# Second MLP of a two-block network: five down chunks as seven quadrant products

**Trace summary.** The page is one execution under the profiler, slowest core; times in us unless marked ns, Lnnn a source line. Parts: engine busy times, 40 slices in busy tenths (PEclk is TensorE's granted clock), DMA queues, the critical chain, the costliest instruction groups (busy, mean ns, idle before and its releaser), DMA issues.

```text
span 2748.9 us, 33651 instructions
## 1 busy us (share of the span) xinstructions
PE 2591.2 (94%) x13052; PEld 1342.9 (49%) x13052; DVE 1533.6 (56%) x2452; ACT 1064.7 (39%) x1318; POOL 846.6 (31%) x557
## 2 busy tenths in 40 slices
PE   6999999887999999999979899888999999999998
PEld 3677666543444444444454444344544444444443
DVE  6255353567745556555585739764335746444435
ACT  3434324124544343434254254243434533434441
POOL 1211122113344454441641322116111233333332
PEclk9999999998999999999989999999999999999999
DMA  7321130301112212221021221010010111111121
GB/s 304 109 76 62 51 123 31 108 31 35 31 62 73 73 58 89 69 81 46 32 92 47 92 93 57 10 67 31 31 46 31 62 46 62 47 62 47 46 77 62
DMA packets 71168, 182.51 MB, mean 66 GB/s; under 512 B 6080, under 2 KB 12640, under 8 KB 64224
## 3 DMA queue, kind: packets, MB, share of 16 engines
q1 hardware_dynamic: 55328, 138.89, 14.9%
q10 hardware_dynamic: 15680, 41.46, 4.4%
HBM read 170.90 MB, written 9.45 MB: 66 GB/s over the span
## 4 chain that ended last, share of the span: by engine, by line
PE 79%; DVE 9%; ACT 4%; DVEq 3%; issue 2%; POOLq 1%; DMA 1%; ACTq 1%; POOL 1%; SPq 0%
PE PS L790 23%; PE PS L791 23%; PE PS L792 23%; DVE XT L2356 1%; PE PS L829 1%; PE PS L1576 1%; DVEq L2355 1%; PE PS L1549 1%; ACT WB L1643 1%; ACT WS L1645 1%; PE PS L1078 1%; DMA Hf<-in_w_ada 1%; POOLq L718 1%; POOLq L716 1%; PE PS L1045 1%
## 5 line engine op out<-in xcount | busy, mean ns | idle before, releaser
L635 POOL TENSOR_TENSOR WB<-WS,WB 128x512 f16<-128x512 f32 x208 | 257.9, 1273 | 1008.4 <-ACT WS L1645 1008.4
L790 PE MATMUL PS<-WB,Hf 128*128 128x512 f16 x1440 | 550.6, 382 | 15.1 <-DVE Hf L2356 5.1
L791 PE MATMUL PS<-WB,Hf 128*128 128x512 f16 x1440 | 549.8, 382 | 0.0
L792 PE MATMUL PS<-WB,Hf 128*128 128x512 f16 x1440 | 549.6, 382 | 0.0
L790 PE MATMUL PS<-XT,WB 128*128 128x512 f16 x1088 | 416.7, 383 | 15.0 <-DVE Hf L2354 9.7
L791 PE MATMUL PS<-XT,WB 128*128 128x512 f16 x1088 | 416.5, 383 | 0.0
L792 PE MATMUL PS<-XT,WB 128*128 128x512 f16 x1088 | 415.9, 382 | 0.0
L2713 DVE SCALAR_TENSOR_TENSOR R<-PS,R 128x512 f32<-128x512 f32 x320 | 220.5, 691 | 266.3 <-PE PS L792 249.2
L660 POOL TENSOR_TENSOR WB<-WS,WB 128x1024 f16<-128x1024 f32 x84 | 189.6, 2257 | 375.6 <-ACT WB L1933 204.9
L649 POOL TENSOR_TENSOR WB<-WS,WB 128x512 f16<-128x512 f32 x128 | 163.9, 1310 | 250.7 <-ACT WS L1645 249.0
L790 PEld LDWEIGHTS PS<-WB,Hf 128*128 128x128 f16 x1440 | 142.0, 99 | 190.6 <-issue 11.6
(11 more groups left out here) (406 smaller groups left out, 3903.2 us busy)
## 6 DMA issues: line engine op xcount, KB each, us to landing
WS<-in_w_ff SPq DMA_DIRECT2D x32, 1024.0 KB, 5.2
WS<-in_mlp_w SPq DMA_DIRECT2D x32, 1024.0 KB, 5.1
WS<-in_w_mix SPq DMA_DIRECT2D x20, 1024.0 KB, 4.8
Hf<-in_w_ada ACTq DMA_DIRECT2D x12, 1024.0 KB, 5.9
Hf<-in_w_ada SPq DMA_DIRECT2D x8, 1024.0 KB, 10.8
WS<-in_w_out SPq DMA_DIRECT2D x8, 1024.0 KB, 5.1
R<-in_x SPq DMA_DIRECT2D x4, 1024.0 KB, 9.7
R<-in_x ACTq DMA_DIRECT2D x2, 2048.0 KB, 7.8
```

The lines of the kernel that those rows point to most:

```text
L635: op = pool.tensor_tensor(WB[:, slot, 1, at:at + n], WS[:, hf, i * n:(i + 1) * n], WB[:, slot, 0, at:at + n], ALU.subtract)
L790: pe.matmul(o, ah, bh, start=(first and k == 0), stop=False, skip_group_check=True)
L791: pe.matmul(o, ah, bl, start=False, stop=False, skip_group_check=True)
L792: mm = pe.matmul(o, al, bh, start=False, stop=(last and k == n - 1), skip_group_check=True)
```

**Starting point.**

| what | before |
|---|---|
| median of three executions | 2749.52 us (2747.79 to 2753.2) |
| profiled execution, its own time | 2750.66 us |
| its span in the trace | 2748.9 us |
| TensorE matmul busy | 2591.2 us, 94% |
| VectorE busy | 1533.6 us, 56% |
| ScalarE busy | 1064.7 us, 39% |
| GpSimd busy | 846.6 us, 31% |
| TensorE share of the chain that ended last | 79% |
| mean granted TensorE clock | 0.974 |

**Computes.**

```python
def squared_relu_mlp(x, w1, w2):
    hdn = jnp.square(jax.nn.relu(jnp.einsum('bld,df->blf', x, w1.astype(jnp.float32))))
    return jnp.einsum('blf,fd->bld', hdn, w2.astype(jnp.float32))
...
        h = layer_norm(ALPHA * h + squared_relu_mlp(h, mlp_w1[l], mlp_w2[l]), ln3_g[l], ln3_b[l])
```

**Change tried.** Down chunks 2 to 6 of the second MLP become seven quadrant products each. A product is four row tiles of two depth steps of three matmuls (24 matmuls), so a chunk has 168 matmuls in place of 192. Three of the four outputs are built up in PSUM: a product with `first=False` goes on accumulating in the banks of the product before, once VectorE has added them into `R`. VectorE has 28 such additions in a chunk in place of 16. The hidden rows are needed as seven forms, three quadrants and four sums: VectorE makes the sums (`row_sum`) and the remainders (`row_lo`), ScalarE the rounded parts (`row_hi`). The weights of a down chunk are also needed as seven forms, four of them made by VectorE's differences (`stream_sums`). The forms of weights and rows take whichever of 8 places in `WB` and of the places in `H` comes free first. Each remainder that GpSimd computes for a form is two instructions of 512 columns; before it was one of 1024 columns for an up form and eight of 512 for a down chunk.

```diff
-        FAST_CHUNKS = [C[m] + 2 * u - 1 for m in ("mlp1", "mlp2") for u in FAST[m]]
+        FAST_DOWN = range(2, NF - 1)
+        FAST_CHUNKS = ([C[m] + 2 * u - 1 for m in ("mlp1", "mlp2") for u in FAST[m]] +
+                       [C["mlp2"] + 2 * u + 2 for u in FAST_DOWN])
...
+        DOWN_PRODUCTS = (("q21", "a12", 0, 0, True), ("q11", "a11", 0, 0, True), ("t2", "s2", 0, 1, False),
+                         ("t3", "s3", 1, 1, False), ("t4", "a22", 1, 0, False), ("t1", "s1", 1, 1, True),
+                         ("q22", "s4", 0, 1, False))
+        WEIGHT_FORMS = ("q11", "q21", "q22", "t1", "t2", "t3", "t4")
+        WEIGHT_QUADS = ("q11", "q21", "q12", "q22")
+        ROW_FORMS = ("a12", "a11", "a22", "s1", "s3", "s2", "s4")
...
+        PLACE_OF = {"s1": "a22", "s3": "a21", "s2": "a11", "s4": "a12"}
...
+            chunks = [("D", 0)] + [x for u in range(2, NF) for x in (("U", u), ("D", u - 1))] + [("D", NF - 1)]
+            for kind, u in chunks:
+                for form in forms_of(kind, u):
+                    free.sort(key=lambda x: x[0])
+                    _, at, ready = free.pop(0)
+                    places[kind, u, form] = at, ready
+                for form in forms_of(kind, u):
+                    key, ready = uses[kind, u, form]
+                    free.append((key, places[kind, u, form][0], ready))
+            return places
...
+            def stream_forms(kind, u):
+                base = form_base(kind, u)
+                for form in FORM_INDEX:
+                    pool.wait_ge(form_hi, 6 * base + (1 if kind == "D" and form == "q21" else FORM_HI[form]))
+                    for k in range(2):
+                        part = slice(2 * k, 2 * k + 2) if kind == "U" else slice(k, k + 1)
+                        pool.tensor_tensor(weight_form(kind, u, form, 1)[:, part, :], weight_stage(kind, form)[:, part, :],
+                                           weight_form(kind, u, form, 0)[:, part, :], ALU.subtract)
+                    pool.drain().then_inc(form_lo, 1)
+                pool.sem_inc(w_stage_free, 2)
+                pool.drain().then_inc(w_split, 1)
...
+                        stream_quads(0)
+                        for u in range(2, NF):
+                            stream_forms("U", u)
+                            if u - 1 in FAST_DOWN:
+                                stream_forms("D", u - 1)
+                            else:
+                                stream_quads(u - 1)
+                        stream_quads(NF - 1)
...
+                def down_product(u, i):
+                    form, rows, _, _, first = DOWN_PRODUCTS[i]
+                    pe.wait_ge(form_lo, 7 * form_base("D", u) + FORM_INDEX[form] + 1)
+                    pe.wait_ge(h_lo, 7 * (u - 2) + ROW_FORMS.index(rows) + 1)
+                    for t in range(4):
+                        b = wide_bank()
+                        gemm(PS[:, b, :], lambda k: tuple(row_form(u, rows, l)[:, k, t * P:(t + 1) * P] for l in range(2)),
+                             lambda k: tuple(weight_form("D", u, form, l)[:, k, :] for l in range(2)), 2,
+                             first=first).then_inc(job_done, 1)
+                        J[0] += 1
...
+                        if u == 2:
+                            for k in range(K[0] - 4, K[0]):
+                                need_side(pe, k)
+                            pe.wait_ge(corner_sums, 8)
+                        if u > 1:
+                            for i in range(6):
+                                up_product(u, i)
+                        assert J[0] == down_job0(u - 1)
+                        if u - 1 in FAST_DOWN:
+                            for i in range(7):
+                                down_product(u - 1, i)
+                                if i == 0:
+                                    up_product(u, 6)
+                            continue
...
+                def row_hi(u, name):
+                    place = PLACE_OF.get(name, name)
+                    if name in PLACE_OF:
+                        act.wait_ge(h_sum, 4 * (u - 2) + ("s1", "s3", "s2", "s4").index(name) + 1)
+                    act.wait_ge(*ROW_AT[u, name][1])
+                    for f in range(2):
+                        op = act.activation(as_tile(row_form(u, name, 0)[:, f, :], place), row_tile(u, place, f), ACT.Copy)
+                    op.then_inc(h_hi, 1)
...
+                        at, x = FAST_BASE[m] + u - 2, ("D", u - 1)
+                        y = ("U", u + 1) if u < NF - 1 else ("D", NF - 1)
+                        def keep(i, job, f):
+                            act.wait_ge(up_done, 14 * at + job + 1)
+                            bank = 4 + (2 if job in (6, 7) else 0) + f
+                            act.activation(kept(m, i, f), PS[:, bank, :], ACT.Copy).then_inc(up_kept, 1)
...
+                        act.wait_ge(up_sum, 6 * at)
+                        if u - 1 in FAST_DOWN:
+                            row_hi(u - 1, "s2")
+                            row_hi(u - 1, "s4")
+                        for f in range(2):
+                            keep(0, f, f)
+                        stream_half(*x, 0)
+                        squares(0)
+                        stream_half(*x, 1)
+                        for f in range(2):
+                            keep(1, 4 + f, f)
+                        stream_sum(*x, 1)
+                        for f in range(2):
+                            keep(0, 6 + f, f)
+                        stream_sum(*x, 2)
+                        squares(1)
+                        stream_sum(*x, 3)
+                        squares(2)
+                        stream_sum(*x, 4)
+                        row_hi(u, "a12")
+                        stream_half(*y, 0)
+                        last_squares(u)
+                        row_hi(u, "a11")
+                        stream_half(*y, 1)
+                        row_hi(u, "a22")
+                        stream_sum(*y, 1)
+                        if u in FAST_DOWN:
+                            row_hi(u, "s1")
+                        else:
+                            row_hi(u, "a21")
+                        stream_sum(*y, 2)
+                        if u in FAST_DOWN and u > 2:
+                            row_hi(u, "s3")
+                        stream_sum(*y, 3)
+                        stream_sum(*y, 4)
...
+                def tile_sum(u, n):
+                    at, f, name = FAST_BASE[m] + u - 2, n % 2, ("a11", "a12", "a22")[n // 2]
+                    bank, i, job, copy = ((6, 0, 2, 1), (4, 0, 8, 5), (6, 1, 10, 3))[n // 2]
+                    dve.wait_ge(up_kept, 6 * at + copy + f)
+                    dve.wait_ge(up_done, 14 * at + job + f + 1)
+                    dve.drain()
+                    dve.tensor_tensor(row_tile(u, name, f), as_tile(PS[:, bank + f, :], name), as_tile(kept(m, i, f), name),
+                                      ALU.add).then_inc(up_sum, 1)
+                def row_lo(u, name):
+                    place = PLACE_OF.get(name, name)
+                    names = ROW_FORMS if u in FAST_DOWN else ROW_BLOCKS
+                    dve.wait_ge(h_hi, 7 * (u - 2) + names.index(name) + 1)
+                    for f in range(2):
+                        op = dve.tensor_tensor(as_tile(row_form(u, name, 1)[:, f, :], place), row_tile(u, place, f),
+                                               as_tile(row_form(u, name, 0)[:, f, :], place), ALU.subtract)
+                    op.then_inc(h_lo, 1)
+                def row_sum(u, name):
+                    a, b, op = {"s1": ("a21", "a22", ALU.add), "s3": ("a11", "a21", ALU.subtract),
+                                "s2": ("a22", "a11", ALU.subtract), "s4": ("a12", "a11", ALU.subtract)}[name]
+                    dst = PLACE_OF[name]
+                    dve.wait_ge(last_square, u - 1)
+                    dve.drain()
+                    by = lambda x, f: (row_tile(u, x, f).rearrange("p (a n) -> p a n", a=2) if x in ("a11", "a12") else
+                                       row_tile(u, x, f))
+                    for f in range(2):
+                        last_op = dve.tensor_tensor(by(dst, f), by(a, f), by(b, f), op)
+                    last_op.then_inc(h_sum, 1)
...
+                def down_sums(u, i):
+                    _, _, half, n, _ = DOWN_PRODUCTS[i]
+                    for t in range(4):
+                        jj = J[0]
+                        J[0] += 1
+                        dve.drain()
+                        dve.wait_ge(job_done, jj + 1)
+                        gated_add(jj % 4, 4 * half + t, n, None, False, F_SCALE)
+                def second_stream():
+                    for u in range(1, NF):
+                        if u > 1:
+                            if u - 1 in FAST_DOWN:
+                                row_sum(u - 1, "s2")
+                                row_lo(u - 1, "s3")
+                                row_sum(u - 1, "s4")
+                                row_lo(u - 1, "s2")
```

(182 more changed lines are left out.)

98 lines of the change are left out of this document (90 added, 8 removed).

**Outcome.** Slower: a run takes 0.68% more time than it did.

The kernel takes 2767.89 us (2765.01 to 2774.03, four executions) after 2749.48 us: a ratio of 1.0068, with a 95% interval of 1.0048 to 1.0088. It became slower by 0.7%, 18 us; forecast were 2742 us, and 2757 us was the top of the range.

What follows compares the result with a forecast made beforehand. TensorE was taken to bound the kernel, busy at full clock; 26 us of matmuls removed, less about 18 to 19 us given back in waits before the third product of up chunks, gave 2742 us, range 2729 to 2757 us.

Steps and rivals of the forecast that it cites:

- What is removed: Second MLP's down chunks: 24 matmuls fewer in each of five chunks, all on the path, 5 times 5.2 us, 26 us.
- Where it is given back: Before an up chunk's third product: TensorE waits 3 to 5.5 us for a ScalarE copy queued behind VectorE's late sum s4.
- How often: The wait before the third product holds for up chunks 4 to 7, and less for 3.
- Additions: VectorE's 28 additions per down chunk, 0.75 us each; 20 of them (15.0 us) counted towards the delay before the third product.
- About 18 to 19 us of the 26 are given back: Second MLP: waits before the third product of up chunks return 18 to 19 us of the 26 us removed.
- The rival named ahead: GpSimd's more frequent instructions lengthen VectorE's remainders and sums; 8 us lost in four periods, 2757 us; slower by over 0.2%: 0.23.
- late forms of weights: Rival's other half: late weight forms pass the delay round the single staging buffer; within the same 8 us per period.

**Why the prediction was wrong.**

Forecast was 2742 us (2729 to 2757); measured were 2767.9 us, slower by 0.68% (0.48 to 0.88%). The main cause is TensorE's wait for a ScalarE copy before the third product of up chunks 3 to 7, five times 3.8 to 4.6 us, 21.3 us in all, and the half clock behind it, TensorE at 1.2 in place of 2.4 GHz, 12.5 us. The copy stood in ScalarE's queue behind the rounding of a row sum that VectorE, busy with the change's new work, had ready only late. Together 33.8 us, the two outweigh the 25.9 us of matmuls that the change removes. With nothing altered but ScalarE's order, so that copies that free TensorE stand ahead of work that waits for VectorE or for the staging buffer, the second MLP took 614.0 us in place of 636.0 us, and the kernel 0.9973 of the time before (0.9964 to 0.9983) in place of 1.0068.

- **What is removed: right.** 24 matmuls in each of five chunks, 26 us by the forecast; the profiles have 13052 matmuls before and 12932 after, 25.9 us at 0.2158 us each.
- **Where it is given back: right.** The forecast was that VectorE's burst after the down chunk's second product holds up the row sum s4, ScalarE's rounding of it, the copies queued behind that, and so the third product (t1), by 3 to 5.5 us. The waits were 3.84, 4.28, 4.28, 4.62 and 4.28 us, released by that copy. With the copy ahead of the roundings, t1 waited 0.3 us in one up chunk and else not. That the length came out so well has some luck in it: in up chunks 4 to 7 the burst's ten half remainders took 10.9 to 12.5 us (forecast 6.9 to 9.3) and its four weight differences 4.9 to 5.6 us (forecast 7.3).
- **How often: a little wrong.** It was to hold for up chunks 4 to 7 and less for 3. Up chunk 3 waited 3.84 us too.
- **Additions: left out.** All delay was summed up at t1. In fact VectorE was late in the down products as well, and TensorE stood ten times, 6.7 us in all, for a bank to be added into `R`.
- **The step that failed: "About 18 to 19 us of the 26 are given back".** This term priced a wait at its length and every matmul at 0.216 us. After four of the five waits the granted clock was 0.5 and matmuls started 0.43 us apart for over 5 us, after the other one for 3.4 us; that is 12.5 us, and no term holds it. With that, the wait in up chunk 3 and the additions, 40.5 us were given back (21.3 + 6.7 + 12.5), not 18.5 us. That the half clock is a cost of its own was shown by filling the wait with 16 matmuls whose result nobody reads: in up chunk 4 the third product started 4.3 us late with them as without them, the half clock behind it was gone, the second MLP took 626.8 us, and the kernel 1.0002 (0.9991 to 1.0014) of the time before.
- **The rival named ahead: wrong in its cause.** The slow side was to come from GpSimd's more frequent instructions, which would lengthen VectorE's work. With one instruction of 1024 columns in place of the two of 512, VectorE's weight differences took 1.82 us, not 1.38 us, TensorE's waits for additions rose from 5.1 to 15.6 us, and the kernel took 1.0101 (1.0086 to 1.0116) of the time before. The finer instructions helped. The rival's other half, late forms of weights, did not show: no wait of TensorE in the second MLP is put down to a weight form. Its own sum was off as well: with 8 us lost four times, 2749.5 - 26 + 32 is 2755.5 us and not 2757 us.
- **What the runs add.** Moving only the copy for t1 was not enough: a wait of 2.4 to 3.0 us came up before the next product but one, with the clock falling behind four of the five, the second MLP took 627.2 us, and the kernel stood at 0.9998 (0.9988 to 1.0007) of the time before. With all such copies moved, waits for VectorE remain: of the 25.9 us removed the second MLP kept 7.4 us (621.4 to 614.0). Making VectorE's row sums and first tile sums ahead of its remainders as well gave 612.5 us, no clear gain. That the rest is VectorE's load is argued from those waits; no run took work off VectorE.

**What to carry to other kernels.**

When a busy TensorE gets a wait that it did not have, price the wait and the half clock behind it; here a wait of 4 us cost up to 7 us. When work is added to a helper engine, look first at what in its queue stands ahead of the instruction that frees the bottleneck: the copy was ready to run and stood behind a rounding that waited for another engine. Move all such instructions at once: here moving one alone brought back 8.8 of 22.0 us, since a wait came up at the next product that needed a copy.

**What the runs showed of the hardware.**

The length of a wait alone did not tell whether the clock fell, or what that cost. In the kernel after, the 96 matmuls behind a wait of 4.28 us, the one before 2485.9 us, lost 1.7 us, and those behind one of the same length, before 2405.9 us, 2.8 us. With the copies for t1 moved, the clock fell after waits of 2.43, 3.04, 2.86 and 2.77 us and not after one of 2.75 us; with all copies moved, it fell after one of four waits of 2.2 us. A few matmuls behind a wait could still run at the full clock, as TensorE's timeline behind the wait of 2.43 us shows (by the starts; 2.27 us idle in the row):

```profile
2337.75 0.38 PE L934 MATMUL PS<-S,WB 128*128 128x512 f16 x1 [2.27 <-ACT S L2210]
...
2338.83 0.48 PE L936 MATMUL PS<-S,WB 128*128 128x512 f16 x1
2339.10 0.63 PE L934 MATMUL PS<-S,WB 128*128 128x512 f16 x1
2339.53 0.63 PE L935 MATMUL PS<-S,WB 128*128 128x512 f16 x1
```
